# Squares of the input, two rotary tables and two projection chunks of an encoder kernel are put elsewhere

### What is the reference?

```python
def rmsnorm(x, g):
    y = xf * lax.rsqrt(jnp.mean(xf * xf, axis=-1, keepdims=True) + EPS)
    return (y * g).astype(x.dtype)

z = h @ w_in                                   # h = rmsnorm(x, ev_norm)
c_q, c_kv, k_pe, qkv_b = split(z, ...)         # 256, 128, 32, 3*512 columns
q_a = rmsnorm(c_q, q_norm) @ w_q_up            # mixer A's queries
kv  = rmsnorm(c_kv, kv_norm) @ w_kv_up         # mixer A's keys and values
k_pe, q_pe = apply_rope(...)                   # rotary of A
q_b, k_b = apply_rope(qkv_b[:, :, 0..1])       # rotary of B
o = concatenate([mla_attention(...), dilated_attention(q_b, k_b, v_b)]) @ w_out
```

### Which lines change?

The squares of the input are all made by ScalarE, and VectorE adds them up one behind the other; the semaphores sq_dve and sq_added go. The scaling of tBk and tBq moves in GpSimd's list from ahead of the slot loop to the slot behind vB 5. In the list of slots A 2 changes places with B 5, and A 3 with B 9; everything that is computed from the list (loads and their places, splits, lags) follows.

```diff
 def _slots():
-    s += [("vA", 0), ("vB", 6), ("vB", 7), ("A", 0), ("B", 0), ("A", 1)] + [("B", i) for i in range(1, 5)] + [("A", 2)]
-    s += [("B", i) for i in range(5, 9)] + [("A", 3)] + [("B", i) for i in range(9, 16)] + [None, None]
+    s += [("vA", 0), ("vB", 6), ("vB", 7), ("A", 0), ("B", 0), ("A", 1)] + [("B", i) for i in range(1, 6)] + [("A", 2)]
+    s += [("B", i) for i in range(6, 10)] + [("A", 3)] + [("B", i) for i in range(10, 16)] + [None, None]
...
             def first_norm():
-                pe.wait_ge(sq_summed, 3)
+                pe.wait_ge(sq_summed, KT - 1)
...
-            for k in range(0, KT, 2):
+            for k in range(KT):
                 nc.scalar.activation(sq[:, k, :], x_all[:, k, :], ACT.Square).then_inc(sq_act, 1)
...
-            for k in range(1, KT, 2):
-                tt(sq[:, k, :], x_all[:, k, :], x_all[:, k, :], mul).then_inc(sq_dve, 1)
-            for n, (a, b) in enumerate(((0, 2), (4, 6), (0, 4))):
-                if n < 2:
-                    dve.wait_ge(sq_added, 2 * n + 2)
-                else:
-                    dve.wait_ge(sq_summed, 2)
-                tt(sq[:, a, :], sq[:, a, :], sq[:, b, :], add).then_inc(sq_summed, 1)
+            for k in range(1, KT):
+                dve.wait_ge(sq_act, k + 1)
+                if k > 1:
+                    dve.wait_ge(sq_summed, k - 1)
+                tt(sq[:, 0, :], sq[:, 0, :], sq[:, k, :], add).then_inc(sq_summed, 1)
...
-            for j in range(4):
-                pool.wait_ge(sq_act, j + 1)
-                pool.wait_ge(sq_dve, j + 1)
-                tt(sq[:, 2 * j, :], sq[:, 2 * j, :], sq[:, 2 * j + 1, :], add).then_inc(sq_added, 1)
-
             pool.wait_ge(tK_landed, 16)
             pool.wait_ge(rms_done, 1)
             tt(tK[0:2 * ROPE, :], tK[0:2 * ROPE, :], rms[0:2 * ROPE, :], mul).then_inc(tab_done, 1)
             pool.wait_ge(tB_landed, 16)
-            tt(tBk[:], tBk[:], twice(rms[:]), mul).then_inc(tab_done, 1)
             pool.wait_ge(tBq_landed, 16)
-            tt(tBq[:], tBq[:], twice(rms[:, 0:W]), mul).then_inc(tab_done, 1)
...
                     nc.gpsimd.memset(qB[:], 0.0).then_inc(zero_done, 1)
+                    tt(tBk[:], tBk[:], twice(rms[:]), mul).then_inc(tab_done, 1)
+                    tt(tBq[:], tBq[:], twice(rms[:, 0:W]), mul).then_inc(tab_done, 1)
```

More of the change, by code:

```diff
@@ L346, in build @@
                 "own_silu_done").split()]
-        w_lo_ready, xn_lo_done, sq_dve, sq_summed, rms_done, rcol_done, c_done, cn_kv_done, cn_q_done, kpe_done, kpe_step, vB_dve, \
+        w_lo_ready, xn_lo_done, sq_summed, rms_done, rcol_done, c_done, cn_kv_done, cn_q_done, kpe_done, kpe_step, vB_dve, \
             qA_step, qA_done, ropeB_done, kB_done, qB_done, min_done, rden_done, pt_dve, o_dve, res_high, res_done, xb_low, gate_sum, gate_done, up_done, \
@@ L351, in build @@
             own_hid_done, hP_done, own_summed, y_gained, fin_dve = [sem(n) for n in (
-                "w_lo_ready xn_lo_done sq_dve sq_summed rms_done rcol_done c_done cn_kv_done cn_q_done kpe_done kpe_step vB_dve "
+                "w_lo_ready xn_lo_done sq_summed rms_done rcol_done c_done cn_kv_done cn_q_done kpe_done kpe_step vB_dve "
                 "qA_step qA_done ropeB_done kB_done qB_done min_done rden_done pt_dve o_dve res_high res_done xb_low gate_sum gate_done up_done "
@@ L355, in build @@
                 "own_hid_done hP_done own_summed y_gained fin_dve").split()]
-        xo_done, tab_done, sq_added, xq_done, cn_lo_done, ropeB_mul, norm_done, acc_done, srms_done, hid_done, bt_done, \
+        xo_done, tab_done, xq_done, cn_lo_done, ropeB_mul, norm_done, acc_done, srms_done, hid_done, bt_done, \
             zero_done = [sem(n) for n in (
-                "xo_done tab_done sq_added xq_done cn_lo_done ropeB_mul norm_done acc_done srms_done hid_done bt_done "
+                "xo_done tab_done xq_done cn_lo_done ropeB_mul norm_done acc_done srms_done hid_done bt_done "
                 "zero_done").split()]
```

### Where does the old version spend its time?

The page is one execution under the profiler, slowest core; times in us unless marked ns, Lnnn a source line. Parts: engine busy times, 40 slices in busy tenths (PEclk is TensorE's granted clock), DMA queues, the critical chain, the costliest instruction groups (busy, mean ns, idle before and its releaser), DMA issues.

```text
span 471.7 us, 7339 instructions; the slowest of 8 cores (469.8 to 471.7 us)
## 1 busy us (share of the span) xinstructions
PE 437.4 (93%) x2750; PEld 349.0 (74%) x2750; DVE 272.2 (58%) x446; ACT 225.4 (48%) x401; POOL 69.6 (15%) x73
## 2 busy tenths in 40 slices
PE   1897999899999987999999999999989999899994
PEld 0575887576767887999999999999979894333531
DVE  1768635646545246799988886666566662311101
ACT  2632465474755236756766664565555542401201
POOL 1443101523334202050000000011100000000000
PEclk9997999999999997999999999999999999999998
DMA  7974312220105658999998788977599997999992
GB/s 190 336 216 131 91 47 73 86 71 2 44 14 211 211 193 248 334 335 338 315 365 254 212 249 248 316 242 222 212 294 327 345 321 226 321 336 348 320 323 74
DMA packets 33602, 106.61 MB, mean 226 GB/s; under 512 B 3936, under 2 KB 5728, under 8 KB 33568
## 3 DMA queue, kind: packets, MB, share of 16 engines
q1 hardware_dynamic: 32832, 104.85, 69.8%
q10 hardware_dynamic: 736, 1.31, 0.8%
HBM read 105.88 MB, written 0.26 MB: 225 GB/s over the span
## 4 chain that ended last, share of the span: by engine, by line
PE 79%; DVE 10%; ACT 4%; issue 3%; DMA 2%; POOL 1%; SPq 0%; ACTq 0%; DVEq 0%; POOLq 0%
PE ps L508 25%; PE ps L664 13%; PE ps L509 11%; DVE w_lo L1139 3%; PE ps L733 3%; PE ps L501 3%; PE ps L502 3%; PE ps L503 3%; PE ps L570 2%; PE ps L562 2%; DMA x_all<-in_xT 2%; PE ps L589 2%; PE ps L770 2%; PE ps L723 2%; PE ps L665 1%
## 5 line engine op out<-in xcount | busy, mean ns | idle before, releaser
L508 PE MATMUL ps<-xb,w_hi 128*128 128x368 f32 x240 | 72.5, 370 | 3.1 <-DVE xb L1243 3.1
L508 PE MATMUL ps<-xb,wf_hi 128*128 128x368 f32 x240 | 69.4, 361 | 0.5 <-DVE xb L1243 0.5
L509 PE MATMUL ps<-xb,w_lo 128*128 128x184 f32 x240 | 60.6, 253 | 0.0
L509 PE MATMUL ps<-xb,wf_lo 128*128 128x184 f32 x240 | 59.2, 247 | 0.0
L508 PEld LDWEIGHTS ps<-xb,w_hi 128*128 128x128 f32 x240 | 46.7, 194 | 4.3 <-DVE xb L1243 2.9
L1139 DVE TENSOR_TENSOR w_lo<-w_raw,w_hi 128x512 fp32r<-128x512 f32 (+2 forms) x37 | 37.1, 1009 | 19.7 <-ACT w_hi L866 19.6
L509 PEld LDWEIGHTS ps<-xb,w_lo 128*128 128x128 f32 x240 | 47.5, 198 | 0.0
L509 PEld LDWEIGHTS ps<-xb,wf_lo 128*128 128x128 f32 x240 | 45.9, 191 | 0.0
L508 PEld LDWEIGHTS ps<-xb,wf_hi 128*128 128x128 f32 x240 | 45.1, 188 | 0.7 <-DVE xb L1243 0.7
L866 ACT ACTIVATE w_hi<-w_raw 128x512 fp32r<-128x512 f32 (+2 forms) x37 | 27.1, 740 | 15.9 <-PE ps L503 7.5
L501 PE MATMUL ps<-xn_hi,w_hi 128*128 128x512 f32 (+1 forms) x48 | 21.7, 453 | 12.3 <-DVE xn_lo L1338 12.3
(11 more groups left out here) (267 smaller groups left out, 995.7 us busy)
## 6 DMA issues: line engine op xcount, KB each, us to landing
w_early<-in_w_u SPq DMA_DIRECT2D x36, 512.0 KB, 14.2
w_early<-in_w_d SPq DMA_DIRECT2D x24, 512.0 KB, 11.7
w_raw<-in_w_u SPq DMA_DIRECT2D x19, 512.0 KB, 10.3
w_early<-in_w_c SPq DMA_DIRECT2D x12, 512.0 KB, 7.3
w_raw<-in_w_d SPq DMA_DIRECT2D x11, 512.0 KB, 9.2
w_late<-in_w_u SPq DMA_DIRECT2D x10, 512.0 KB, 17.4
w_raw<-in_w_B SPq DMA_DIRECT2D x16, 256.0 KB, 2.7
w_raw<-in_w_eo SPq DMA_DIRECT2D x8, 512.0 KB, 5.0
```

The source lines that it names most:

```text
L508: mm(halves(dst[:, 0:2 * n], n), lhs[0], pair, start=first, stop=False, skip_group_check=True)
L509: return mm(dst[:, 0:n], lhs[1], pair[:, 0, :], start=False, stop=final, skip_group_check=True)
```

### How long did it take before?

| | |
|---|---|
| runs of the kernel, median (3 runs) | 473.98 us (473.53 to 474.74) |
| the profiled execution's own time | 473.46 us |
| its span, slowest core (3) | 471.7 us |
| spans of the eight cores | 469.8 to 471.7 us |
| TensorE matmul busy | 437.4 us, 93% of the span |
| VectorE, ScalarE, GpSimd busy | 272.2, 225.4, 69.6 us |
| DMA, mean over the span | 226 GB/s |

### What did the forecast say?

TensorE, busy 93% of core 3's 471.7 us span, was taken as the bound: 471.7 - 6.0 (front) + 0.5 (A chunks) = 466.2. Core 0, at 466.7, became longest, giving 468.5 and a median of 469.0, range 466.0 to 471.7.

### What happened to the run time?

The kernel now needs 0.95% less time.

The changed kernel's median is 469.5 us (five runs) against 473.5 us for the kernel before, run beside it (five runs); the ratio is 0.9905 with a 95% interval of 0.9881 to 0.9929. The forecast was 469.0 in a range of 466.0 to 471.7.

A forecast was written before the change was run, and what follows sets the result against it.

The forecast's parts named there:

- Squares: Ahead of L524: sum ready 4.3 us earlier, but only TensorE's 0.80 wait is gained.
- Tables: Ahead of L837: without tBk and tBq beside VectorE's splits, the 2.48 wait and 2.7 of slow stretch go.
- The tables' new place: After cn_q, beside vB7's low-part split: the split may wait for both tables; cost 0, without cover 3.8.
- The A chunks: Swapping A2 with B5 and A3 with B9: 3.0 removed, about 3.5 added, 0.5 us lost.
- outputs wait for the pt copy: After B5's matmuls: B5's longer split delays ScalarE's swapped copies by 0.3, so the first outputs wait 0.55.
- B10: Chunk behind A3: waits 1.55 for ScalarE's copies of A's keys, ready 2.95 behind turn 9.
- turn 11: Waits 0.9 more for ScalarE's swapped keys and GpSimd's normalising, coming 7.7 behind turn 9.
- Rival 1: New waits of 1.55 and 0.9 bring the lower clock on one of eight cores: +1.6, 470.6; chance 0.22.
- rival 4: Idling at B6, B10 and turn 11 each costs a full slow stretch of 2.7: 474.7; chance 0.04.
- Rival 2: Copies of the keys are hidden, so the A part gives 2 to 3 us: 466.2; chance 0.18.
- rival 3: c_kv stays late or the clock drops anyway; the front gives only 3 to 3.5: 471.7; chance 0.08.
- rival 5: GpSimd's tables in their new place hold up vA and vB7 by 3.8: 472.8; chance 0.03.

The follow-up runs named there:

- e7: Only the squares changed, against the kernel before; none of its times counts, L524 to L837 is 12.40 us.
- e2: Only the scaling of the two tables moved later, against the kernel before; 470.0, 470.3 and 471.8 us, ratio 0.9928.
- e8: e1 with tBk alone scaled in its old place again; 472.2 us (one run).
- e9: e1 with both tables back ahead of the slot loop, but GpSimd waiting until c_q is written; 470.2 us (one run).
- e1: The changed kernel with the slots in their old order, so squares and tables only; 469.3 and 469.6 us.
- e11: e4's order again, run beside e10 on the same chip; 466.2, 466.2 and 466.5 us.
- e4: The changed kernel with A3 back in its old slot, so only A2 moved; 466.8 and 467.3 us, ratio 0.9845.
- e6: The changed kernel with A2 back in its old slot, so only A3 moved; 471.2 us (one run).
- e3: Only the slots of A2, A3, B5 and B9 changed, against the kernel before; 473.3 to 475.1 us, ratio 0.9997.
- e5: The changed kernel with ScalarE's copies of A's keys ahead of the turned tile's copy and the split; 467.8 us (one run).
- e10: The changed kernel again, unaltered, beside e11 on the same chip; 468.4 and 469.4 us.

### Why was the prediction right, and where it was not?

**Squares: right.** They give the wait at L524, 0.8 on core 3, and nothing more (e7, e2). The row of VectorE shows seven adds in 5.46 us beside ScalarE's squares, 0.78 each where 0.70 was reckoned; that costs nothing, as the sum is ready at 23.97 and L524 starts at 26.93. GpSimd has none on sq.

**Tables: right, in mechanism and size.** L837 waits no more, the lower clock behind it is gone, the first two stretches give 5.5 on core 3 where 2.48 + 2.7 = 5.2 were counted. The lock is shown by e8 (2.35 for 2.37) and by e9. The Trainium skill ("SBUF — State Buffer", section "Who interferes with whom") calls it an exclusive lock held for the whole instruction; the runs agree, and splits that went on at a reduced rate would have lost less than the whole 2.37. One reading was weaker than the prediction took it: c_kv ran at 0.61 with no GpSimd operation beside it, as tBq had ended at 39.69 and c_kv began at 40.24. That an operation with one input in PSUM is not held is shown by kpe in e9, 0.68 beside tBq.

**The tables' new place: cost right, the step wrong.** I let them lie beside vB7's split and hold it for both. That split runs 48.73 to 49.42 and holds tBk instead; it was A0's that stood still, for tBk alone, and took 1.71 us. Both have room, and cn_q ends at 47.56 against a start of vA at 49.51, 1.95 left where I had 2.0. The miss had no price, as A0's chunk starts at 57.94, 6.1 behind its split.

**The A chunks: the sum right by terms that cancel.** The forecast was 0.5 lost, the measurement 0.6 at full clock. By terms:

| step | predicted | measured |
|---|---|---|
| outputs wait for the pt copy | 0.55 | 0, but B4 waits 0.15 (L501) |
| B6 | 0.4 | 0.26 |
| B10 | 1.55, ready 2.95 behind turn 9 | 1.47, 2.98 behind turn 9 |
| turn 11 | 0.9, at 7.7 behind turn 9 | 0.68, at 7.70 |

Three are real and near. The first is not: the pt copy ran 82.40 to 82.99 and the outputs began at 83.09. I let B5's longer split push the swapped copies back by 0.3, but ScalarE was idle for 3.62 ahead of them, waiting for VectorE's rotated queries (L1208), so the split pushes nothing there. It pushes an earlier copy instead, for which B4 waits 0.15.

In TensorE's idle time the new waits come to 2.6 where I had 3.4, about as much as the two that went (1.86 + 0.66): over the middle TensorE is idle for 3.73 in e1 and for 3.79 in the changed kernel. The middle is longer by 0.55, so nearly all of that is time in which TensorE is busy, not idle. I credited 0.25 for each wait that went and charged nothing for the new ones. e11 shows no such credit: against e1 it has 2.10 less idle time and a middle shorter by 2.0. So one term was 0.9 too high and one 1.0 too low, and that the sum came out at 0.5 is luck.

The term that was mis-sized in earnest is what A3's move removes. I gave each move its own wait, 1.86 and 0.66. e4 and e11 show that A2's move removes both: in them A3 stands in its old slot and doesn't wait. VectorE's rows of core 2, first in e1 and then in e11, show why:

```profile
99.82 1.55 DVE L1139 TENSOR_TENSOR w_lo<-w_raw,w_hi 128x512 fp32r<-128x512 f32 x1
101.29 0.68 DVE L1199 TENSOR_TENSOR kB<-kB,sw 128x512 f32<-128x512 f32 x1
...
102.24 0.35 DVE L1208 TENSOR_TENSOR qB<-ps,tBq 64x184 f32<-64x184 f32 x1
```

```profile
95.49 1.52 DVE L1199 TENSOR_TENSOR kB<-kB,sw 128x512 f32<-128x512 f32 x1
...
98.25 0.68 DVE L1139 TENSOR_TENSOR w_lo<-w_raw,w_hi 128x512 fp32r<-128x512 f32 x1
...
99.20 0.35 DVE L1208 TENSOR_TENSOR qB<-ps,tBq 64x184 f32<-64x184 f32 x1
```

A3 waits for the swapped queries, and these for L1208. In e1 the turned keys (L1199), three slots behind the second chunk of keys B5, fall in the same slot as L1208 and stand ahead of it, behind a split that takes 1.55 beside GpSimd. With A2 between B5 and B6 the three slots end one chunk earlier: the keys are done before, and the split takes 0.68. L1208 then ends 2.25 ahead of the time at which TensorE is ready for A3 (101.80), against 0.82 in e1 (103.41).

So A2's move gives 97.1 - 95.1 = 2.0. A3's costs 99.0 - 97.1 = 1.9 alone (e6), where it still takes its own wait away, and 97.7 - 95.1 = 2.6 on top of A2's, where there is none left to take: 1.47 + 0.68 and some 0.2 behind each. The two together are the 0.6. My forecast called the pair a small loss and did not see that half of it was a gain worth keeping.

**The lower clock: better than forecast, and it hides the 0.6.** Rival 1 gave the new waits one such stretch on one of eight cores, rival 4 one each. The traces have none there. Counted over before, after, e1, e3, e5, e8, e9 and e10, by the wait of TensorE ahead of the stretch:

| wait, us | kernels | cores with a longer stretch behind it |
|---|---|---|
| 2.48 at L837 | before, e3 | 11 of 16 |
| 1.86 at A2 | before, e1, e8, e9 | 18 of 32 |
| 1.72 at L837 | e8 | 3 of 8 |
| 1.47 at B10, 0.68 at turn 11 | after, e3, e10 | 0 of 24 |
| 1.32 at turn 11, 0.70 at L589 | e5 | 0 of 8 |

Behind 1.86 the stretch costs 1.6. A kernel of eight cores is timed by the slowest, and each of these four kernels had at least two such cores. So the moved chunks cost 0.6 on a core that is spared and save 98.7 - 97.7 = 1.0 on one that is not: e1 with 469.3 and 469.6 and the changed kernel with 468.1 to 469.8 are equal, and e3 against before is 0.9997. The counts suggest that the length of the wait decides, but it is not shown, and it can't be all: in before and e8 all nine cores that kept the full clock behind L837 fell to the lower one behind the same 1.86 at A2, of the seven that fell at L837 only three fell again, and without a wait at L837 (e1, e9) it was 6 of 16. Nor are short waits safe: see core 6 below. The Trainium skill ("TensorE: Matmul & The Clock Gate", section "HAM oscillation — how this bites in real kernels") says that idling between bursts costs clock anew; the trace agrees for the waits of 1.72 and more, and not for the waits in the changed kernel's middle, whose longest is 1.47. So rivals 1 and 4 fell. Rival 2 fell at B10 and turn 11, rival 3 at L837 (no wait on any core), rival 5 at 50 us.

**Which core ends last.** Averaged over the cores, the first output product L733 starts at 138.4 us instead of 143.4 and the span is 465.6 instead of 470.7: 5.1 each, so behind the touched part nothing changes on the average. Some 0.9 of the earlier start of L733 on core 3 is there before L524 (27.4 against 29.1, of which 0.8 is the wait); I can't ascribe it to the change. The slowest core gained less (471.7 to 467.5, 4.2) because of core 6: from its last output product (L733 at 166.52) to the end it takes 301.0 us, where it took 299.7 before. Two windows of core 6 show what happened, after the change and then before it, about the same work:

```profile
398.00:402.00 4.00, 4.00 (x12) 1.39 (x11) 1.47 (x3) 1.91 (x2) 0.00 (x0) 0.57 0.95 305
...
403.00:407.00 4.00, 4.00 (x21) 1.68 (x23) 1.67 (x3) 2.17 (x3) 0.00 (x0) 1.00 0.93 352
```

A row of ScalarE on either side of that window, after the change and then before it:

```profile
395.45 0.59 ACT L866 ACTIVATE rows<-ps 64x512 f32<-64x512 f32 x1 [1.50 <-PE ps L665]
...
421.56 0.68 ACT L1118 ACTIVATE own_silu<-ps,small 64x512 f32<-64x512 f32 x1 [6.73 <-PE ps L665]
```

```profile
400.69 0.59 ACT L866 ACTIVATE rows<-ps 64x512 f32<-64x512 f32 x1 [1.50 <-PE ps L665]
...
425.03 0.68 ACT L1118 ACTIVATE own_silu<-ps,small 64x512 f32<-64x512 f32 x1 [6.72 <-PE ps L665]
```

The granted clock is 0.57 in place of 1.00, so most of the window ran at 1.2 GHz, and the lead of core 6 over the kernel before falls from 5.24 (395.45 against 400.69) to 3.47 (421.56 against 425.03): 1.8 us. Just ahead TensorE waits 0.94 and 0.85, 1.5 us apart. In before, after, e1, e3, e5, e8, e9, e10 and e11 all 72 cores have these two waits (0.9 and 0.85), and only this one fell. So the forecast, which had the time from 176 us on as nothing but an earlier start, holds on the average and missed 1.8 us on core 6, a stretch at the lower clock that comes by chance as far as these traces tell. Without it core 0 would have been the last, as forecast, with 467.1 against 466.7.

The prediction also gave every other core at most one stretch at the lower clock before. Core 7 had two (L837 to L841 5.38, and a middle of 98.7), with no effect on the sum, since it is not among the last after the change.

### What carries over to other kernels?

Ahead of a critical VectorE operation with two inputs in SBUF, look at what GpSimd reads from SBUF in the same microseconds: its duration is to be added (2.35 for 2.37 in e8), and it costs nothing where TensorE has room (e1, e9). When two like steps are moved together, measure each alone: here one was worth 2.0 us and the other, on top of it, cost 2.6, and the pair looked like nothing. Count a wait of TensorE with the clock that it may cost and over all the cores, since the slowest is timed: it was 1.6 us more behind 1.86 us of waiting on over half of the cores, and nothing behind 1.47, though 0.94 and 0.85 close together cost one core 1.8 elsewhere.

### What did the hardware show that I had not expected?

The same instruction stream on eight cores drew the lower clock behind one and the same wait on some cores and not on others (18 of 32 behind 1.86 us), so its cost on the slowest core is the full 1.6 us while its mean is 0.9. What a core drew at one wait went with what it drew at the next: behind a wait at L837, nine of nine that had kept the full clock lost it at A2, and three of seven that had not. And a matmul burst behind a wait loses more than the wait: A3's move, on top of A2's, added 1.47 + 0.68 = 2.15 of waiting and 2.6 of time.
